# The last differential head's fill in another order, and the sliding loop's row exchange on TensorE

## What was changed

In the sliding loop, jobs 3 to 8 exchange their rows by an fp32 matmul (`rotate(c + 3, 7)`) in place of the four copies; the sine multiply reads the matmul's bank and goes ahead of `inverse(c)`, and `values` waits for it, as both use bank 7. The counts of the copies' semaphore follow. In the last differential head the pieces of the output projection and the conversions `final_hi` stand one or two places later, and the piece of half 2 behind the last head (k-tiles 0 to 4, without context) is dropped, so that those tiles are computed in `out_projection`. In all output projections ScalarE's split of a coming weight half stands ahead of the square instead of behind it.

```diff
@@ -195,9 +195,9 @@
             st.ctx_norm.early = True
         if st.kind == "out":
             st.ahead, st.done, st.banks = {"sb": (4, (7, 7, 7, 0), (7, 6, 2, 3)), "sw": (4, (7, 7, 7, 7), (6, 1, 2, 3)),
-                                           "o0": (4, (7, 7, 5, 0), (5, 1, 2, 3)),
+                                           "o0": (4, (7, 7, 0, 0), (5, 1, 2, 3)),
                                            "o1": (3, (7, 7, 0, 0), (6, 1, 2, 3))}[st.w]
-            st.ctx_done, st.ctx_banks = (7, 7, 0, 0), (6, 0, 4, 7)
+            st.ctx_banks = (6, 0, 4, 7)
     return plan
 
 def build_program(nc, a, y_out):
@@ -383,7 +383,7 @@
         trig, dve_link = sem("trig"), sem("dve_link")
         swapped = sem("swapped")
         SWAP = 4 * 16
-        SW_SWAPS, DIFF_SWAPS = 6, 14
+        DIFF_SWAPS = 14
 
         def swap_rows(pool, dst, src, rows, blocks):
 
@@ -416,7 +416,7 @@
                        wh=sticks.wh0, zc=sticks.zc0, sp=sticks.sp0, spl=sticks.spl0, wl=sticks.wl0),
                 record(z=sticks.z1, cum=sticks.cum1, e1=sticks.e11, ln=sticks.ln1, sph=sticks.sph1, e2=sticks.e21,
                        wh=sticks.wh1, zc=sticks.zc1, sp=sticks.sp1, spl=sticks.spl1, wl=sticks.wl1)]
-        S = lend(pe="hm:9 rot:3 vtr:1 sc:8 tr:16 pvd:8",
+        S = lend(pe="hm:9 rot:9 vtr:1 sc:8 tr:16 pvd:8",
                  act="sqf:9 lnq:9 rr:9 kh:1 vh:1 qh:8 pe:64 es:8 pth:16 oh:8",
                  dve="qs:9 qn:9 t2:9 vf:1 kl:1 vl:1 ql:8 mx:8 nm:8 sk:8 ptl:16 den:8 rc0:8 pn:16 ol:8",
                  pool="sinks:8 vz:2 rc:9 rp:9")
@@ -458,7 +458,7 @@
             pe.matmul(bank, w_hi, r_lo, start=False, stop=False, skip_group_check=skip)
             return pe.matmul(bank, w_hi, r_hi, start=False, stop=stop, skip_group_check=skip)
 
-        def project(pe, slot, n, bank, rh, rl, norm=None, ctx_args=None, ks=range(KT), ready=None, ctx_ks=None):
+        def project(pe, slot, n, bank, rh, rl, norm=None, ctx_args=None, ks=range(KT), ready=None):
 
             if 0 in ks:
                 pe.wait_ge(lo_done[slot], START + n + 1)
@@ -471,7 +471,7 @@
                                   rh[:, k, :], k == 0, k == KT - 1)
             if ctx_args is not None:
                 cbank, ch, cl = ctx_args
-                for k in ks if ctx_ks is None else ctx_ks:
+                for k in ks:
                     last = three_pass(pe, cbank, wtile(wl, slot, k), wtile(wh, slot, k), cl[:, k, :],
                                       ch[:, k, :], k == 0, k == KT - 1)
             if KT - 1 in ks:
@@ -644,7 +644,7 @@
                         pool.wait_ge(w.cx, START + 4 * h + t + 1)
                         pool.wait_ge(w.rp, n - 1)
                         swap_rows(pool, tmp[:, 3 - t, :], tmp[:, t, :], 32, (0, HEAD))
-                        pool.wait_ge(swapped, h * 2 * SWAP + SWAP * (SW_SWAPS + t - 1))
+                        pool.wait_ge(swapped, h * 2 * SWAP + SWAP * (t - 1))
                     pool.tensor_tensor(tmp[:, t, :], tmp[:, t, :], tmp[:, 4, :], ALU.mult).then_inc(w.rc, 1)
                     pool.wait_ge(w.t2, n + 1)
                     pool.wait_ge(w.rc, n + 1)
@@ -675,12 +675,7 @@
 
                 def rope(job):
                     a_, b_ = tmp[:, job % 2 * 2, :], tmp[:, job % 2 * 2 + 1, :]
-                    if job < 3:
-                        pool.wait_ge(w.rot, base.rot + job + 1)
-                    else:
-                        pool.wait_ge(w.qn, base.qn + job + 1)
-                        swap_rows(pool, b_, a_, 8, (0, HEAD))
-                        pool.wait_ge(swapped, SWAP * (job - 2))
+                    pool.wait_ge(w.rot, base.rot + job + 1)
                     pool.tensor_tensor(a_, a_, sw.cos[:, :], ALU.mult).then_inc(w.rc, 1)
                     pool.wait_ge(w.t2, base.t2 + job + 1)
                     pool.wait_ge(w.rc, base.rc + job + 1)
@@ -707,7 +702,7 @@
                         pool.wait_ge(w.qf, base.qf + job + 1)
                         pool.wait_ge(w.rp, base.rp + job)
                         swap_rows(pool, tmp[:, 3, :], tmp[:, 0, :], 32, (0, HEAD))
-                        pool.wait_ge(swapped, SWAP * (SW_SWAPS + DIFF_SWAPS + job - 2))
+                        pool.wait_ge(swapped, SWAP * (DIFF_SWAPS + job - 2))
                     pool.tensor_tensor(tmp[:, t, :], tmp[:, t, :], tmp[:, 4, :], ALU.mult).then_inc(w.rc, 1)
                     pool.wait_ge(w.t2, base.t2 + job + 1)
                     pool.wait_ge(w.rc, base.rc + job + 1)
@@ -1011,7 +1006,7 @@
                     if c == 0:
                         pe.wait_ge(w.vz, base.vz + 2)
                     pe.wait_ge(w.ol, base.ol + c)
-                    pe.wait_ge(w.lnq, base.lnq + min(c + 5, 9))
+                    pe.wait_ge(w.t2, base.t2 + min(c + 5, 9))
                     for t in range(NBLK):
                         n_ = 256 if t < 3 else P
                         for n, (a_, b_) in enumerate(((sw.v_l, sw.pt_h), (sw.v_h, sw.pt_l), (sw.v_h, sw.pt_h))):
@@ -1039,6 +1034,8 @@
                         out_part(st.following, 0, range(0, 2))
                     if c:
                         turned(c - 1, 1)
+                    if c < 6:
+                        rotate(c + 3, 7)
                     if c < 5:
                         project(pe, *query_half(c + 3), ps[:, 6, :], act_h, act_l, ks=range(4, 8))
                     if c > 4:
@@ -1333,8 +1330,6 @@
                     v_turned(h)
                     if more and not first:
                         x_part(g, 0, range(0, 4))
-                    elif not more:
-                        out_part(st.following, 0, range(0, 1))
                     turned(h, 0)
                     if more and not first:
                         x_part(g, 0, range(4, 8))
@@ -1350,7 +1345,7 @@
                     if more:
                         x_part(g, 1, range(0, 4))
                     else:
-                        out_part(st.following, 0, range(1, 2))
+                        out_part(st.following, 0, range(0, 1))
                     values(h, 0)
                     scores(h, 3)
                     if more:
@@ -1359,7 +1354,7 @@
                     if more:
                         c_part(g, 1)
                     else:
-                        out_part(st.following, 0, range(2, 3))
+                        out_part(st.following, 0, range(1, 2))
                     scores(h, 4)
                     if more:
                         x_part(g, 2, range(0, 4))
@@ -1367,7 +1362,7 @@
                     if more:
                         x_part(g, 2, range(4, 8))
                     else:
-                        out_part(st.following, 0, range(3, 4))
+                        out_part(st.following, 0, range(2, 4))
                     values(h, 1)
                     scores(h, 5)
                     if more:
@@ -1408,18 +1403,17 @@
                 out_part(st.following, 1, range(5, 6))
                 out_part(st.following, 0, range(6, 7))
                 out_part(st.following, 1, range(6, 7))
-                out_part(st.following, 2, range(0, 5), ctx=False)
 
             def out_operands(st):
 
                 return {"sb": (o_h, o_l, (B.ol, START, 1)), "sw": (sw.o_h, sw.o_l, (S.ol, S.base.ol, 1)),
                         "o0": (act_h, act_l, (A.fl, START, 2)), "o1": (act_h, act_l, (G.fl, G.base.fl, 1))}[st.w]
 
-            def out_part(st, t, ks, ctx=True):
+            def out_part(st, t, ks):
 
                 oh, ol, ready = out_operands(st)
                 project(pe, *half(st, t), ps[:, st.banks[t], :], oh, ol, ks=ks, ready=ready,
-                        ctx_args=(ps[:, st.ctx_banks[t], 0:CTX], actc_h, actc_l) if st.ctx and ctx else None)
+                        ctx_args=(ps[:, st.ctx_banks[t], 0:CTX], actc_h, actc_l) if st.ctx else None)
 
             def out_projection(st):
                 r = st.n["res"]
@@ -1429,7 +1423,7 @@
                     if st.ctx:
                         pe.wait_ge(cup_done, START + 8 * st.n["cres"] + t - 3)
                     project(pe, *half(st, t), ps[:, st.banks[t], :], oh, ol, ks=range(st.done[t], KT),
-                            ready=ready if t == 0 else None, ctx_ks=range(st.ctx_done[t], KT),
+                            ready=ready if t == 0 else None,
                             ctx_args=(ps[:, st.ctx_banks[t], 0:CTX], actc_h, actc_l) if st.ctx else None)
                 for t in range(4, 8):
                     pe.wait_ge(xup_done, START + 8 * r + t - 3)
@@ -2027,14 +2021,12 @@
                 def head(h, first, more):
                     g = h + 1
                     v_hi(h)
-                    if not more:
-                        final_hi(0)
                     if not first:
                         squares_of(h - 1, h + 1)
                     p_hi(h, 0)
+                    exponentials(h, 1)
                     if not more:
-                        final_hi(1)
-                    exponentials(h, 1)
+                        final_hi(0)
                     if more:
```

(31 more changed lines are left out.)

## The program it belongs to

```python
def sliding_window_attention(h, positions, w_in, w_out, q_gain, k_gain, sinks):
    ...
    q = rms_norm(q, q_gain)
    k = rms_norm(k, k_gain)
    cos, sin = rope_angles(positions)
    q = apply_partial_rope(q, cos[:, :, None, None, :], sin[:, :, None, None, :])
    k = apply_partial_rope(k, cos[:, :, None, :], sin[:, :, None, :])
    scores = jnp.einsum('bntkgd,bnskd->bnkgts', qb, k_band).astype(jnp.float32) * (HEAD_DIM ** -0.5)
    ...
    probs = p / (jnp.sum(p, axis=-1, keepdims=True) + jnp.exp(sink - m))
    o = jnp.einsum('bnkgts,bnskd->bntkgd', probs.astype(v_band.dtype), v_band)
    return o.reshape(b, s, SW_Q_HEADS * HEAD_DIM) @ w_out

def diff_attention_mixer(hx, hc, w_in, ...):
    ...
    def attend(qb, keys, vals):
        s = jnp.einsum('bqhmd,bkhmd->bhmqk', qb, keys).astype(f32) * ATTN_SCALE
        p = jax.nn.softmax(s, axis=-1)
        a = p[:, :, 0] - lam * p[:, :, 1]
        return jnp.einsum('bhqk,bkhe->bqhe', a.astype(vals.dtype), vals)
    ...
    def finish(o, g):
        o = rms_norm_2(o, subln_g, SUBLN_EPS) * (1.0 - lam_init)
        return o.reshape(o.shape[:2] + (A_WIDTH,)) * jax.nn.silu(g)
x = x + gate_x[:, None] * (ox @ w_o[i])
ctx = ctx + gate_c * (oc @ w_o[i])
```

## Where the time went without the edit

| | before |
|---|---|
| median of 3 runs | 2841.89 us (2841.43 to 2842.65) |
| profiled execution, its own time | 2839.38 us |
| span of the profiled execution | 2837.6 us |
| TensorE matmul, busy | 2735.7 us (96%), x14040 |
| VectorE, busy | 1626.7 us (57%) |
| ScalarE, busy | 1135.4 us (40%) |
| GpSimd, busy | 261.3 us (9%) |
| mean granted TensorE clock | 0.985 of full speed |

### Its profile

One profiled execution on the slowest core, in us unless ns is written; L12 is line 12 of the kernel. 1 busy time (PEld: TensorE's weight loads), 2 busy tenths in 40 slices (PEclk: granted clock), 3 DMA queues, 4 the chain that ended last, 5 costly groups with the idle time before them and its releaser, 6 DMA issues.

```text
span 2837.6 us, 38296 instructions
## 1 busy us (share of the span) xinstructions
PE 2735.7 (96%) x14040; PEld 2272.8 (80%) x14040; DVE 1626.7 (57%) x2483; ACT 1135.4 (40%) x1774; POOL 261.3 (9%) x336
## 2 busy tenths in 40 slices
PE   8999999999999999999988999999999997999998
PEld 6888888888888878888777788887788886878776
DVE  5666466665666454442576544424677676457775
ACT  5322156654332142321454432223455555345543
POOL 0000000000000010000131000000121122021111
PEclk9999999999999999999999999999999998989999
DMA  5444421223444433332211333322121210111212
GB/s 174 136 130 151 127 75 51 59 60 105 134 130 149 133 107 100 89 103 90 81 39 39 104 89 103 98 94 67 53 57 48 55 48 25 50 49 38 56 36 67
DMA packets 333227, 241.18 MB, mean 85 GB/s; under 512 B 10000, under 2 KB 311184, under 8 KB 333008
## 3 DMA queue, kind: packets, MB, share of 16 engines
q1 hardware_dynamic: 321168, 205.50, 24.5%
q0 software_dynamic: 11968, 34.49, 4.3%
HBM read 231.96 MB, written 2.10 MB: 82 GB/s over the span
## 4 chain that ended last, share of the span: by engine, by line
PE 86%; DVE 7%; ACT 4%; issue 2%; DMA 1%; POOL 0%; SPq 0%; ACTq 0%; DVEq 0%; POOLq 0%
PE ps L457 25%; PE ps L459 25%; PE ps L458 25%; PE ps L776 2%; PE ps L1144 2%; PE ps L1291 2%; ACT apr L1989 1%; DVE wl L452 1%; PE ps L1117 1%; PE ps L891 1%; DVE tmp L506 1%; PE ps L895 1%; ACT sw_pr L1730 1%; DVE bw_pt_l L2686 1%; DVE sw_pr L2562 1%
## 5 line engine op out<-in xcount | busy, mean ns | idle before, releaser
L457 PE MATMUL ps<-act_h,wl 128*128 128x512 f32 x2224 | 887.4, 399 | 14.8 <-DVE act_l L2192 8.6
L459 PE MATMUL ps<-act_h,wh 128*128 128x512 f32 x2224 | 869.6, 391 | 0.0
L458 PE MATMUL ps<-act_l,wh 128*128 128x512 f32 x2224 | 868.7, 391 | 0.0
L452 DVE TENSOR_TENSOR wl<-raw,wh 128x1024 fp32r<-128x1024 f32 x382 | 466.2, 1235 | 366.9 <-ACT wh L448 364.3
L448 ACT ACTIVATE wh<-raw 128x1024 fp32r<-128x1024 f32 x382 | 393.7, 1051 | 430.9 <-PE ps L459 346.4
L457 PEld LDWEIGHTS ps<-act_h,wl 128*128 128x128 f32 x2224 | 419.3, 189 | 104.3 <-DVE wl L452 10.2
L459 PEld LDWEIGHTS ps<-act_h,wh 128*128 128x128 f32 x2224 | 418.9, 188 | 89.4
L458 PEld LDWEIGHTS ps<-act_l,wh 128*128 128x128 f32 x2224 | 419.8, 189 | 85.2 <-issue 3.1
L457 PE MATMUL ps<-h_h,wl 128*128 (+1 forms) x704 | 278.4, 396 | 0.0
L458 PE MATMUL ps<-h_l,wh 128*128 (+1 forms) x704 | 278.4, 396 | 0.0
L459 PE MATMUL ps<-h_h,wh 128*128 (+1 forms) x704 | 278.4, 396 | 0.0
(11 more groups left out here) (329 smaller groups left out, 3876.8 us busy)
## 6 DMA issues: line engine op xcount, KB each, us to landing
raw<-in_ffn_w_gate_up SPq DMA_DIRECT2D x176, 512.0 KB, 3.9
raw<-in_ffn_w_down SPq DMA_DIRECT2D x88, 512.0 KB, 3.7
raw<-in_a_w_in SPq DMA_DIRECT2D x32, 512.0 KB, 4.2
wmod<-in_w_mod POOLq DMA_DIRECT2D x48, 256.0 KB, 3.2
xc<-in_w_mod POOLq DMA_DIRECT2D x48, 256.0 KB, 3.2
raw<-in_sb_w_in SPq DMA_DIRECT2D x24, 512.0 KB, 3.9
raw<-in_b_w_in SPq DMA_DIRECT2D x20, 512.0 KB, 3.8
raw<-in_w_o SPq DMA_DIRECT2D x16, 512.0 KB, 3.9
```

What stands on the lines that cost most here:

```text
L452: dve.tensor_tensor(wl[:, slot, :], raw[:, slot % RAWS, :], f32(wh[:, slot, :]), ALU.subtract).then_inc(lo_done[slot], 1)
L457: pe.matmul(bank, w_lo, r_hi, start=start, stop=False, skip_group_check=skip)
L458: pe.matmul(bank, w_hi, r_lo, start=False, stop=False, skip_group_check=skip)
L459: return pe.matmul(bank, w_hi, r_hi, start=False, stop=stop, skip_group_check=skip)
```

## A guess before measuring

The prediction took TensorE (96% busy) to bound the kernel. From 2841.9 us it took 2 us for the sliding loop and a net 0.8 us for the last differential head: about 2839 us, range 2834.0 to 2845.5.

## Timing with the edit

New time over old: 0.9957, so close to no change.

| | before | after |
|---|---|---|
| median, runs side by side | 2841.66 us (2838.82 to 2843.19, 6 runs) | 2829.30 us (2825.98 to 2833.07, 6 runs) |
| ratio, 95% interval | | 0.9957 (0.9946 to 0.9968) |
| profiled execution, time and span | 2839.38 and 2837.6 us | 2825.98 and 2823.6 us |
| mean granted TensorE clock | 0.985 | 0.990 |
| GpSimd, busy | 261.3 us | 242.6 us |

The account below looks back on a forecast made before the run.

Parts of the forecast that it names:

- The sliding loop: Sliding loop: TensorE's idle 1.64 us takes the rotation, VectorE's cycle shortens about 0.6 us; minus 2 us in all.
- GpSimd's copies: Sliding loop: the 24 row copies leave GpSimd's queue, which isn't waited for there; no size given.
- The first wait of the last head: Last differential head, start: later pieces and conversions take 3.8 us plus about 1 us off a chain where TensorE idles.
- delays the last scores by about 1.2 us: Last differential head: the piece behind step 3 now has two k-tiles and delays the last scores by about 1.2 us.
- The tail: Wait for the last head's norm: dropping 15 matmuls removes 3.4 us of cover, giving about 2.8 us of new wait.
- The order of splits: Output projections: the changed order of splits should cost nothing.

## Looking back

### Why the prediction was wrong

I forecast 2839 us (2834.0 to 2845.5); it became 2829.3 us. The parts, one by one:

**The sliding loop: mechanism right, the term too small.** I expected TensorE's idle time to take the rotation and VectorE's cycle to shorten by about 0.6 us in four or five chunks, 2 us in all, with about 0.5 us of slack left to TensorE. The stage gained 4.4 us with this part alone (whole kernel: ratio 0.9981, 5.4 us). In the changed kernel, from one head-mean matmul to the next, three intervals shrank by 0.7 us each (15.54 to 14.84 us), the one ahead of them by 1.9 us (17.00 to 15.11), the first by nothing (11.35 to 11.39), and 0.4 us came behind the last. No slack was left: of 1.64 us of wait the shorter period took 0.70 and the rotation, a matmul of 1.02 us, the rest, and TensorE shows no wait in such a chunk any more. Of the 0.7 us on VectorE about 0.6 us are the sine multiply, and in the chunks shown 0.1 us comes from the denominators, which take 1.10 instead of 1.18 to 1.20 us. The matmuls added without the new order cost nothing that can be measured (0.9997), and the new order with the copies kept made the kernel slower (1.0023).

**GpSimd's copies: the step that their queue "isn't waited for here" was too quick.** The copies cost nothing in their old place. But their landing decides when the sine can run, and the sine decides when GpSimd's add runs. With the sine early and the copies kept, VectorE waited 0.72 us for them, and the add fell beside the normalise multiplies, which took 2.16 us instead of 1.12. The Trainium skill, "SBUF — State Buffer", section "Who interferes with whom", says that a VectorE instruction with two SBUF inputs contends with a GpSimd instruction that reads SBUF, and that a two-port mode of tensor_scalar holds the shared pair for the whole instruction. This trace agrees that the two contend: both engines' instructions stretch where they overlap (GpSimd's add 1.82 us against 1.30 us in the changed kernel). That one of them holds the pair for its whole length, no run here shows.

**The first wait of the last head: the size came, the split didn't.** I counted 3.8 us of waiting for GpSimd's remainders plus about 1 us of waiting for ScalarE off the head's chain. With the piece and the conversions later, the next scores did come 4.8 us earlier in the head, and its first half went from 25.86 to 21.52 us, 4.3 us. But these were not waits alone. With the wait left as it is and only filled with matmuls, the clock stayed full and the first half was 3.0 us shorter. The two overlap, and how the 4.3 us divide between them is not shown.

**The step that failed: "delays the last scores by about 1.2 us".** I put a k-tile's price on the head's chain in its second half, and the sum had no term for the clock. Both were wrong. The tile, about 1.1 us at full clock, stands ahead of a wait: before, TensorE waited 0.53 us behind the one tile there even at half clock, and with two tiles it still waited 1.03 us. With the second tile moved away the second half took 23.93 us, and with it 23.94 us; so the tile cost nothing. And the granted clock in the second half, 0.70 before with half-clock stretches of 10.2 and 6.8 us, was 1.00 in the changed kernel, and the second half shrank from 28.76 to 23.94 us. The same values took 2.35 us instead of 4.13, and the last transposes, tiles and values 6.01 us instead of 8.76. Instead of a loss of 1.2 us there was a gain of 4.8 us, the largest single miss.

**The tail: mechanism right, the term too small.** I expected about 2.8 us of new wait once the 15 filling matmuls go. The wait was 3.07 us, and the clock then fell for 3.4 us, which costs half of that, 1.7 us: 4.8 us together. With the piece kept the tail had no wait, the clock stayed full, and the kernel took 2827.7 us against 2836.0 without it.

**The order of splits** cost nothing where it can be read apart, as forecast: behind the stick-breaking and the sliding stages the lead is constant over the projections. For the projections of the second block it is not tested by itself.

**The main cause.** Two parts make the kernel faster by about the same amount. The sliding part alone gives 5.4 us by its ratio: VectorE's sine multiply moved into VectorE's wait for ScalarE, which takes 0.7 us from a steady chunk, and TensorE's idle time took in the rotation. The last head's part alone gives 4.3 us: 9.1 us off the head (4.3 us in the first half, from waits and the clock behind them, and 4.8 us in the second, where TensorE ran at full clock instead of half), less 4.8 us in the tail. Together that is 9.7 us, and 12.2 us was measured, with 9.1 at the near end of the interval. In the two profiled executions the rest lies in half-clock stretches elsewhere, behind the output projection above all (3.7 us between it and the banded loop). That place gained in each of the four kernels with the new head (3.7, 1.1, 3.4 and 2.3 us) and in none of the four other kernels with the old one, so the gain comes with the new head; why, and why its size differs so much, is not shown.

**What stays open.** Why the clock falls late in the head for 3.4 us or not at all in the new order and for 10.2 and 6.8 us in the old. In five kernels with the old head, the one with the first wait filled among them, both long stretches were there; in four with the new head neither was. Filling the first wait took away the first stretch only, and taking out the second tile changed nothing late. What is left is the head's earlier course as a whole, which I could not take apart. The Trainium skill, "TensorE: Matmul & The Clock Gate", section "What's actually happening", says that the clock gate is set by how busy TensorE has recently been. The filled wait agrees with it (clock 1.00 instead of 0.80 over the first half, 3.0 us). That the two orders differ late in the head for this reason is argued, not shown.

### What to carry to other kernels

Ahead of adding to an engine that looks saturated, look at its granted clock in that stretch and at the wait that follows: work that fills TensorE at half clock may lie in a wait at full clock. A wait can be worth more than its length: here a new one of 3.07 us cost 4.8 us. Place an instruction by what the engine waits for at that point, and look which other engine it sets off: the same early multiply gained 5.4 us with its operand made by a matmul, and lost 6.5 us with its operand coming later by copies. Filling work behind a last dependent chain is worth keeping; here its removal cost 4.8 us, more than the 3.4 us that it lasts.

### What the runs showed of the hardware that I had not expected

Fifteen matmuls that nobody reads, put into a wait of 3.8 us, made the kernel 3.7 us faster by the ratio (0.9987, interval 0.9977 to 0.9997): the clock over the first half of the head stayed at 1.00 instead of 0.80, and that half took 22.84 us instead of 25.86. And the head in the new order took 45.44 to 45.49 us in four kernels, at mean clocks of 0.85 to 0.89: its length does not follow the clock there, as the chain over ScalarE and VectorE sets it, while in the old order (54.62 us at 0.75) it was partly TensorE's. Where GpSimd's work stands shows on VectorE too: the small addition of the denominators, 128x8, took 0.17 us where GpSimd's multiply began behind it, and 1.10 to 1.26 us where a multiply or add of GpSimd had begun just before it.
